# Expert retrieval routed in groups of two heads, sums 35 picks behind the dots, constants waited for one by one

## What was changed

Routing now works on a group of two heads, 32 picks, with 11 portions for each of 20 groups. Ahead of the first gather stands group 0 alone. Group 1 is routed within the first 16 dots, and from then on one group is routed in every 32 dots, with scores for one group at a time. The tanh and weight steps also go by 32 picks, so a sum comes 35 picks behind its dot, and VectorE's share of the last sums falls from every second of 64 to every second of 32. The first quarter of q and of keys is loaded on its own ahead of the rest, and each constant is waited for where it is first used. Score buffers are made smaller and doubled by group.

```diff
...
 
 SLOTS = 16
 DIAGS = 4
-HALF_PICKS = PICKS // 2
-LAG = HALF_PICKS + 3
-PORTIONS = 33
-BEST_PORTION = 25
+GROUP_HEADS = 2
+GROUP = GROUP_HEADS * TOPK
+IN_TILE = PICKS // GROUP
+GROUPS = TILES * IN_TILE
+LAG = GROUP + 3
+PORTIONS = 11
+BEST_PORTION = 7
+AHEAD = GROUP // 2
+
+
+def routed_after(n):
+
+    if n < AHEAD:
+        return PORTIONS + -(-PORTIONS * (n + 1) // AHEAD)
+    return min(PORTIONS * GROUPS, 2 * PORTIONS + PORTIONS * (n + 1 - AHEAD) // GROUP)
 
 
 def expert_turns():
 
 
     yield "scores", 0
+    yield "scores", 1
+    for p in range(PORTIONS):
+        yield "route", (0, p)
     yield "hidden", 0
     yield "shifted", 0
-    for p in range(PORTIONS):
-        yield "route", (0, p)
-    yield "scores", 1
+    routed = PORTIONS
     for n in range(TILES * PICKS + LAG):
-        i, k = n // PICKS, n % PICKS
+        i, k, g = n // PICKS, n % PICKS, n // GROUP
         if i < TILES:
             yield "dot", n
-        if k % HALF_PICKS == HALF_PICKS - 1 and i < TILES:
-            yield "cube", n // HALF_PICKS
+        if n % GROUP == GROUP - 1 and i < TILES:
+            yield "cube", g
         if k == PICKS - 1 and i + 1 < TILES:
             yield "shifted", i + 1
-        if n >= LAG - 2 and (n - LAG + 2) % HALF_PICKS == 0 and n < TILES * PICKS + HALF_PICKS:
-            yield "weights", (n - LAG + 2) // HALF_PICKS
+        if n >= LAG - 2 and (n - LAG + 2) % GROUP == 0 and n < TILES * PICKS + LAG - 2:
+            yield "weights", (n - LAG + 2) // GROUP
         if n >= LAG:
             yield "sum", n - LAG
-        if i + 1 < TILES:
-            if k % 3 == 1 and 1 <= k // 3 <= PORTIONS:
-                yield "route", (i + 1, k // 3 - 1)
-            if k == 90:
-                yield "hidden", i + 1
-            if k == 110 and i + 2 < TILES:
-                yield "scores", i + 2
+        if n % GROUP == AHEAD - 6 and g + 2 < GROUPS:
+            yield "scores", g + 2
+        if i < TILES:
+            while routed < routed_after(n):
+                yield "route", (routed // PORTIONS, routed % PORTIONS)
+                routed += 1
+        if k == 100 and i + 1 < TILES:
+            yield "hidden", i + 1
         if k == LAG + 4 and i:
             yield "mean", i - 1
         if k == LAG + 6 and i:
...
 
 def by_vector(v):
 
-    return v >= TILES * PICKS - HALF_PICKS and v % 2 == 0
+    return v >= TILES * PICKS - GROUP and v % 2 == 0
 
 
 def expert_stage(nc, e, l, s_rows):
...
                 def load_gate(i):
                     sp.dma_start(gate[:], e.MOD[i, 5 * D:6 * D].partition_broadcast(P)).then_inc(s.gate, 16)
 
-                load_q(0)
+                sp.dma_start(flat(q[:, 0:BLOCK]), rows(e.QH, 0)[:, 0:BLOCK * P]).then_inc(s.q0, 16)
+                sp.dma_start(ident[:], e.ident).then_inc(s.ident, 16)
+                sp.dma_start(keys[:, 0:BLOCK], e.keys_t[l][:, 0:BLOCK]).then_inc(s.keys0, 16)
+                sp.dma_start(flat(q[:, BLOCK:]), rows(e.QH, 0)[:, BLOCK * P:]).then_inc(s.q, 16)
+                sp.dma_start(keys[:, BLOCK:], e.keys_t[l][:, BLOCK:]).then_inc(s.keys, 16)
                 ld = Loads(sp, s.const)
-                ld(ident[:], e.ident)
-                ld(keys[:], e.keys_t[l])
+                ld(base[:], e.layer_base[l])
+                ld(iota[:], e.iota16)
                 load_x(0)
                 load_mod(0)
-                ld(base[:], e.layer_base[l])
-                ld(iota[:], e.iota16)
                 load_x(1)
                 load_gate(0)
-                ld(gamma[:], e.ln2_g[l].partition_broadcast(P))
-                ld(beta[:], e.ln2_b[l].partition_broadcast(P))
-                assert ld.n == N_CONST
-                sp.wait_ge(s.t, 4)
-                load_q(1)
+                sp.dma_start(gamma[:], e.ln2_g[l].partition_broadcast(P)).then_inc(s.affine, 16)
+                sp.dma_start(beta[:], e.ln2_b[l].partition_broadcast(P)).then_inc(s.affine, 16)
                 sp.wait_ge(s.h, 1)
                 load_mod(1)
-                sp.wait_ge(s.t, 8)
-                load_q(2)
+                sp.wait_ge(s.t, IN_TILE)
+                load_q(1)
...
-                    if kind == "dot" and n % PICKS == 0:
-                        pool.wait_ge(s.idx, tile_of(n) + 1)
+                    if kind == "dot" and n % GROUP == 0:
+                        pool.wait_ge(s.idx, n // GROUP + 1)
                     if turn >= SLOTS:
                         was, m = free[turn - SLOTS]
                         if was == "dot":
...
 
             @block.tensor
             def _(pe):
-                pe.wait_ge(s.const, 16 * N_CONST)
+                pe.wait_ge(s.ident, 16)
                 for kind, n in expert_turns():
                     if kind == "scores":
-                        pe.wait_ge(s.q, 16 * (n + 1))
-                        for b in range(4):
-                            if n or b:
-                                pe.wait_ge(s.qT, 4 * n + b)
-                            for c in range(4):
-                                tr = pe.transpose(pt[:, c * P:(c + 1) * P], q[:, 4 * b + c, :], ident[:])
-                            tr.then_inc(s.t, 1)
-                        for b in range(4):
-                            pe.wait_ge(s.qT, 4 * n + b + 1)
-                            if n or b:
-                                pe.wait_ge(s.sc, 4 * n + b)
-                            for c in range(4):
-                                mm = pe.matmul(ps[:, c * P:(c + 1) * P], qT[:, 4 * b + c, :],
-                                               keys[:, 4 * b + c, :], start=True, stop=True)
-                            mm.then_inc(s.mm, 1)
+                        i, b = n // IN_TILE, n % IN_TILE
+                        if n == 0:
+                            pe.wait_ge(s.q0, 16)
+                        else:
+                            pe.wait_ge(s.q, 16 * (i + 1))
+                            pe.wait_ge(s.qT, n)
+                        for c in range(BLOCK):
+                            tr = pe.transpose(pt[:, c * P:(c + 1) * P], q[:, BLOCK * b + c, :], ident[:])
+                        tr.then_inc(s.t, 1)
+                        pe.wait_ge(s.qT, n + 1)
+                        if n == 0:
+                            pe.wait_ge(s.keys0, 16)
+                        else:
+                            pe.wait_ge(s.keys, 16)
+                            pe.wait_ge(s.sc, n)
+                        for c in range(BLOCK):
+                            mm = pe.matmul(ps[:, c * P:(c + 1) * P], qT[:, c, :], keys[:, BLOCK * b + c, :],
+                                           start=True, stop=True)
+                        mm.then_inc(s.mm, 1)
                     elif kind == "sum" and not by_vector(n):
                         i, k = tile_of(n), n % PICKS
                         if k == 0 and i >= 2:
...
-                        i = n[0]
-                        act.wait_ge(s.best, i + 1)
-                        act.activation(ex[:, i % 2], best[:], ACT.Exp).then_inc(s.exp, 1)
+                        g = n[0]
+                        act.wait_ge(s.best, g + 1)
+                        act.activation(ex[:, g // IN_TILE % 2, heads_of(g)], best[:], ACT.Exp).then_inc(s.exp, 1)
...
-                def route(i):
-                    for b in range(HP):
-                        dve.wait_ge(s.sc, 4 * i + b // 4 + 1)
-                        top16(sc[:, b, :], left[:], sv[:, b, :], si[:, b, :])
+                def route(g):
+                    tile, here = g // IN_TILE, of_group(g)
+                    dve.wait_ge(s.sc, g + 1)
+                    for b in range(BLOCK):
+                        top16(sc[:, g % 2, b, :], left[:], sv[:, b, :], si[:, b, :])
                         yield
                     svh = sv[:].rearrange("p (h s) k -> p h s k", s=2)
                     step(dve.tensor_tensor(cand[:], svh[:, :, 0, :].unsqueeze(3).to_broadcast(wide16),
                                            svh[:, :, 1, :].unsqueeze(2).to_broadcast(wide16), ALU.add))
                     yield
-                    if i:
-                        dve.wait_ge(s.exp, i)
-                    for n in range(HEADS):
+                    if g:
+                        dve.wait_ge(s.exp, g)
+                    for n in range(GROUP_HEADS):
                         top16(flat(cand[:, n]), cleft[:], best[:, n, :], pos[:, n, :])
                         yield
                     step(dve.tensor_copy(tot[:, 0, :], best[:, :, 0]))
-                    dve.tensor_tensor(best[:], best[:], tot[:, 0, :].unsqueeze(2).to_broadcast([P, HEADS, TOPK]),
+                    dve.tensor_tensor(best[:], best[:], tot[:, 0, :].unsqueeze(2).to_broadcast([P, GROUP_HEADS, TOPK]),
                                       ALU.subtract).then_inc(s.best, 1)
                     posf = flat(pos[:])
                     step(dve.tensor_single_scalar(part[:, 0, :], posf, 4, ALU.logical_shift_right))
...
                     step(dve.tensor_copy(partf[:], part[:]))
```

(125 more changed lines are left out.)

## What the kernel has to compute

```python
qh = (xb @ wq).reshape(t, PEER_HEADS, 2, half).astype(jnp.float32)
s = jnp.einsum('thpd,hpnd->thpn', qh, keys)          # 8 heads x 2 halves x 128 keys
sv, si = lax.top_k(s, PEER_TOPK)                     # 16 of 128
cand = (sv[:, :, 0, :, None] + sv[:, :, 1, None, :]).reshape(t, PEER_HEADS, -1)
cidx = (si[:, :, 0, :, None] * PEER_NKEYS + si[:, :, 1, None, :]).reshape(t, PEER_HEADS, -1)
best, pos = lax.top_k(cand, PEER_TOPK)               # 16 of 256
e = jnp.take_along_axis(cidx, pos, -1)
g = jax.nn.softmax(best, -1)
act = jax.nn.gelu(jnp.einsum('thkd,td->thk', u_tab[e], xb).astype(jnp.float32))
return jnp.einsum('thk,thkd->td', (g * act).astype(xb.dtype), v_tab[e])
```

## Baseline

| | before |
|---|---|
| median of 3 runs | 9198.04 us |
| lowest and highest | 9194.07 and 9204.49 us |
| profiled execution, time | 9197.24 us |
| profiled execution, span | 9195.4 us |
| gathers by software-made descriptors | 1342.34 MB, 37.0% of 16 engines' span |
| DVE, PE, POOL busy | 56%, 75%, 39% of the span |

### Profiler output for the unedited kernel

The page is one execution under the profiler, slowest core; times in us unless marked ns, Lnnn a source line. Parts: engine busy times, 40 slices in busy tenths (PEclk is TensorE's granted clock), DMA queues, the critical chain, the costliest instruction groups (busy, mean ns, idle before and its releaser), DMA issues. The chain is left out here.

```text
span 9195.4 us, 80768 instructions
## 1 busy us (share of the span) xinstructions
PE 6883.3 (75%) x29482; PEld 4471.9 (49%) x29482; DVE 5144.9 (56%) x7797; ACT 1684.4 (18%) x3290; POOL 3559.9 (39%) x2894
## 2 busy tenths in 40 slices
PE   6989558788771777777769895587888717777776
PEld 2878448778341223222238783487883513222222
DVE  3532657553557676675435326565535476766754
ACT  0013134311110111111100132243112101111111
POOL 1320512100213777777614205111002137777776
PEclk8989779988885999999989897798878859999999
DMA  4331531121425999999943224311214269999999
GB/s 177 119 107 57 182 137 44 50 58 33 184 82 209 383 409 400 402 409 409 374 168 129 96 64 176 137 47 47 60 56 167 75 228 385 410 406 401 410 409 360
DMA packets 705833, 1943.91 MB, mean 211 GB/s; under 512 B 135157, under 2 KB 210550, under 8 KB 700922
## 3 DMA queue, kind: packets, MB, share of 16 engines
q0 software_dynamic: 368640, 1342.34, 37.0%
q1 hardware_dynamic: 336810, 596.59, 18.4%
HBM read 1798.87 MB, written 146.12 MB: 212 GB/s over the span
## 5 line engine op out<-in xcount | busy, mean ns | idle before, releaser
L659 PE MATMUL expert_acc<-expert_row,expert_diag 128*128 128x512 f32 x4864 | 2377.9, 618 | 962.5 <-DMA expert_row<-in_peer_v,expert_idx 624.0
L780 DVE CUSTOM_DVE_ANT_0 expert_junk<-expert_row,expert_h 128x1024 f32<-128x1024 f32 x1280 | 1552.6, 1221 | 1052.5 <-DMA expert_row<-in_peer_u,expert_idx 1030.2
L659 PEld LDWEIGHTS expert_acc<-expert_row,expert_diag 128*128 128x128 f32 x4864 | 852.1, 192 | 2482.9 <-issue 1178.3
L626 POOL DMA_INDIRECT expert_row<-in_peer_u,expert_idx x1280 | 1229.8, 961 | 716.9 <-issue 336.1
L626 POOL DMA_INDIRECT expert_row<-in_peer_v,expert_idx x1280 | 1241.4, 970 | 471.5 <-issue 293.5
L361 POOL TENSOR_TENSOR proj_wl<-proj_w,proj_wh 128x2048 fp32r<-128x2048 f32 (+1 forms) x80 | 444.8, 5560 | 1192.8 <-DVE proj_wh L405 1192.8
L693 ACT ACTIVATE expert_diag<-expert_ident,expert_wt 128x128 f32<-128x128 f32 x1216 | 472.2, 399 | 2179.6 <-PE expert_acc L659 2099.5
L1146 PE MATMUL mcols_ps<-mcols_w,hidden_hT 128*128 128x256 f32 x2560 | 614.3, 395 | 129.4 <-ACT mcols_o L1155 111.1
L336 PE MATMUL proj_ps<-proj_wl,proj_hT 128*128 128x512 f32 (+1 forms) x1600 | 634.6, 397 | 54.9 <-issue 49.0
L336 PE MATMUL proj_ps<-proj_wh,proj_hT 128*128 128x512 f32 (+1 forms) x1600 | 630.9, 394 | 0.0
L336 PE MATMUL proj_ps<-proj_wh,proj_hTl 128*128 128x512 f32 (+1 forms) x1600 | 630.3, 394 | 0.0
(11 more groups left out here) (456 smaller groups left out, 10086.3 us busy)
## 6 DMA issues: line engine op xcount, KB each, us to landing
proj_w<-in_w_in SPq DMA_DIRECT2D x30, 2048.0 KB, 9.8
mod_w<-in_w_mod SPq DMA_DIRECT2D x24, 2048.0 KB, 7.8
mcols_w<-in_w_in SPq DMA_DIRECT2D x32, 1024.0 KB, 6.5
scratch_PR<-proj_o SPq DMA_DIRECT2D x30, 1024.0 KB, 5.3
rprep_xs<-scratch_PR SPq DMA_DIRECT2D x30, 928.0 KB, 12.4
gprep_xs<-scratch_PR SPq DMA_DIRECT2D x30, 768.0 KB, 8.8
scratch_RQ<-rprep_res SPq DMA_DIRECT2D x10, 2304.0 KB, 7.0
rw_x<-scratch_RQ SPq DMA_DIRECT2D x40, 512.0 KB, 7.2
```

What stands on the lines that cost most here:

```text
L626: pool.indirect_dma_start(out=slot(kind, n), out_offset=None, in_=e.peer_u if kind == "dot" else e.peer_v, in_offset=bass.IndirectOffsetOn ...
L659: mm = pe.matmul(acc[:, i % 2, c, :], diag[:, done % DIAGS, :], slot("sum", n)[:, c * CHUNK:(c + 1) * CHUNK], start=(k == 0), stop=(k == P ...
L780: dve.tensor_tensor_reduce(junk[:, n % 2], slot("dot", n), flat(h[:]), 1.0, 0.0, ALU.mult, ALU.add, hid[:, k:k + 1]).then_inc(s.dot, 1)
```

## Expected

Gathers on full DMA engines at 409 GB/s were taken to bound the expert stage; a 63 us earlier first gather plus 5 us behind it gave 68 us a layer, 136 us in two: 9062 us, range 9032 to 9100 us.

## On the chip

The edit saved 1.6% of the run time.

The changed kernel takes 9043.49 us (median of 4 runs, 9037.74 to 9052.52) against 9199.47 us for the kernel before in its 4 runs, a ratio of 0.9837 with a 95% interval of 0.9822 to 0.9852: 156 us less. In a later set of runs beside the kernel before the medians were 9042.17 and 9185.58 us, 143 us apart, and the ratio was 0.9842 (0.9826 to 0.9859).

The account below looks back on a forecast made before the run.

Parts of the forecast that it names:

- The steady part: Expert stage with full DMA engines: 1280 gathers of 0.52 MB, some 1640 us in each layer, would stay.
- The opening: Time before the first gather of the expert stage: the first gather would start about 63 us earlier.
- the searches for the best 16 of 128: Half-head searches ahead of the first gather: a quarter of 29.1 us would remain, 21.9 us less.
- The searches over the candidates, with their small steps: Eight head searches ahead of the first gather, 21.7 us: 15 us would come off.
- The sum that makes the candidates and the six steps that look up their indices: Ahead of the first gather: 2.3 us each at 2048 elements would become 0.7 us at 512, 11 us less.
- Between the first transpose and the first search: Scores ahead of the first gather: made for one group instead of four, 5 us less.
- the wait for constants: Start of the expert stage: the wait for all constants, 12.4 us, would give perhaps 10 us.
- Behind the first gather: Early dots: about 20 us of transfers lost, but 35 dots instead of 67 before the mixed part; 5 us gain.
- routing beside the first 16 dots: VectorE shared by 16 dots and group 1's routing: 38 us for 16 gathers, losing about 20 us of transfers.
- No stall at the boundaries: Mixed part: 2.56 us of transfers and 1.8 us of VectorE per pick, so no stall expected at group boundaries.
- The strongest way to a slower kernel: Late routing stalls gathers at all 40 group boundaries, 5 us each: 200 us against 136, 9262 us; chance of slower 0.05.
- The forecast margin: Mixed part: each group is routed about nine picks before its gathers are issued.

## Review

### Why the prediction was right

**The main cause.** The kernel is 156 us faster (143 us in a later set of runs) mainly because the gathers, which bound the expert stage at about 410 GB/s, start 68 us sooner in each of two layers: 27 us after the first load of the stage instead of 95. These two openings are 136 of the 145 us that the two expert stages lost. With the whole of tile 0 routed ahead of the first gather again, and nothing else undone, the kernel took 9135.9 us against 9042.2 us, 94 us more. With the joint wait for constants put back alone, a stage grew by 16 us, with the opening at 43 us. An early first gather is not enough by itself: with the whole of tile 0 routed ahead of the dots, but the first 16 gathers still issued as early as in the changed kernel, the ring filled up, GpSimd stood still for 43 us, and the two stages took 55 us more.

**The steady part.** The time in which full DMA engines move the gathers was forecast to stay, as the bytes are the same. It nearly did: 1342.34 MB in both, and from the first to the last gather 1684.5 us against 1690.3 us in the second layer.

**The opening.** This is the time from a stage's first load to its first gather. 63 us less were forecast and 68.0 measured. By the chains of waits of the second layer, the searches for the best 16 of 128 went from 29.1 us for 16 of them to 7.0 for four, 22.1 less (forecast 21.9). The searches over the candidates, with their small steps, went from 21.7 to 6.2 us, 15.5 less (forecast 15). The sum that makes the candidates and the six steps that look up their indices take 0.70 us each at 512 elements, 11 us less in all (forecast 11). Between the first transpose and the first search it is 4.9 us instead of 9.2, 4.3 less (forecast 5). The mis-sized term is the wait for constants: 10 us were forecast, taken off the 12.4 us of the last load's own wait in the chain. But the wait spans the issue of all loads too. From the first load to the first transpose it was 18.1 us and is 3.3, which is 14.8 us less.

**Behind the first gather.** A gain of 5 us a layer was forecast, and 5.8 us came in the second and 3.3 us in the first. The forecast that routing beside the first 16 dots loses some 20 us was somewhat high: 15 us of transfers are lost in the first 100 us against 410 GB/s, 3 to 4 of them in the first window, as the stream starts, and with no routing beside the early dots the gathers take 12 us less (1672.5 against 1684.5). It named the wrong dots, though. During the first 40 us the rate is up to 410 GB/s, since 16 gathers can be issued without any dot, and the dip comes behind them. And the small sum hides larger parts, so that its size was met is partly luck. The loss in the first 300 us shrank by 20 us. The shorter lag is the largest share: with sums 67 picks behind put back alone a stage took 12 us longer, 11 of them between the gathers. But 2 MB of loads (q and modulation of tile 1) that used to go under the routing now compete with the gathers, 5 us by 409 GB/s. Behind the first 300 us the changed kernel loses 14 us against 410 GB/s where the kernel before loses 8. These last two are read from traces and were not tried apart.

**A part that the forecast didn't name.** Scores are now made for one group at a time, and that too bears on the gathers. In the kernel before, TensorE made the scores of a whole tile in one piece while sums were due, ring slots stayed taken, and GpSimd stood still:

```profile
7705.81 0.93 POOL L626 DMA_INDIRECT expert_row<-in_peer_u,expert_idx  x1 [0.30 <-issue]
7716.38 0.94 POOL L626 DMA_INDIRECT expert_row<-in_peer_v,expert_idx  x1 [9.63 <-PE expert_acc L659]
```

It did so three times in the second layer, for 9.6, 8.6 and 5.6 us, and the rate fell to 322 GB/s from 7702 to 7722 us. In the second layer of the changed kernel GpSimd never waits for more than 4.2 us behind the first gather. No run puts the scores of a whole tile back alone, so what this is worth is open.

**No stall at the boundaries.** The strongest way to a slower kernel that was named was that each group's picks come too late for its gathers, at 40 boundaries. The instructions that write or read the pick indices in the changed kernel show how often GpSimd waited for them (us, times):

```profile
  DVE expert_idx L763: 141.8, 2
```

Twice in the whole program, once in each layer, for the very first gather. The forecast margin, each group routed about nine picks before its gathers are issued, was enough.

**What the prediction lacked.** It had no term for the stages that the diff leaves alone. They differ by 15 us in the pair of profiles and by 7 us with a later profile of the changed kernel (5568.7 against 5553.9 and 5561.4 us outside the expert stages), and even the part ahead of the first expert stage varies from 2773 to 2785 us between kernels that are the same there. So 145 to 147 us of the difference are the change's own, beside 136 forecast. The rest of the 156 us is within what the kernel before varies by itself: its medians in three sets of runs were 9199.5, 9177.2 and 9185.6 us. What makes it vary is open.

### What to carry to other kernels

When a stage is bound by transfers, look first for the time before the first of them, and split the work that makes their addresses so that only the first share stands in front; how many transfers can be issued before any result is consumed is also a cushion, and it works only if the consumer follows before it runs out. Work moved out of the opening lands beside the first consumers: here 59 us were taken out by splitting the routing and 12 came back. A lag between the dots and the sums that need their weights cost 12 us a layer here while routing shared VectorE with the dots, and nothing without it (1671.8 against 1672.5 us), so measure it together with what shares that engine.

### What the runs showed of the hardware

The issue of a gather on GpSimd, 0.94 us as a rule, was often stretched when a wide elementwise VectorE instruction with two inputs ran beside it. The longest, in the timeline of the kernel before:

```profile
8218.90 2.29 DVE L717 TENSOR_TENSOR expert_cand<-expert_sv 128x2048 f32<-128x2048 f32 x1
8218.97 3.03 POOL L626 DMA_INDIRECT expert_row<-in_peer_u,expert_idx  x1 [0.30 <-issue]
```

The issue takes 3.03 us, nearly the 0.94 us and the 2.29 us one after the other. In the changed kernel these routing instructions take 0.70 us, and the longest issue is 1.63 us for a dot's gather and 1.96 us for a sum's, the latter beside the 1.23 us addition of beta, which has 1024 elements (least, median and largest ns):

```profile
L639 POOL DMA_INDIRECT expert_row<-in_peer_u,expert_idx x1280: 932/937/1631, 2806.2 to 8942.8; - x183
L639 POOL DMA_INDIRECT expert_row<-in_peer_v,expert_idx x1280: 932/937/1957, 2858.3 to 8992.4; - x183
L795 DVE CUSTOM_DVE_ANT_0 expert_junk<-expert_row,expert_h x1280: 1212/1221/1223, 2810.6 to 8961.9; 128x1024 f32<-128x1024 f32 x183
```

The Trainium skill, page "SBUF — State Buffer", section "SBUF: two separate sides", states that VectorE and GpSimd have a pair of ports in common, which is locked for a whole instruction, and that a VectorE instruction with two SBUF inputs takes it against a GpSimd one that reads SBUF. The stretched issues agree with that, the dots do not: a dot reads two SBUF tiles as well, about 1800 of the 2560 issues in the kernel before ran mostly beside one, and they stayed at a mean of 0.94 us, while no dot of the changed kernel took more than 1.223 us. Beside the 2.28 us reductions of the kernel before, which have one input, the issues stayed at 0.94 us too. The cost was small: the mean issue fell from 961 and 970 ns to 944 and 955 ns, and no run tells whether that moved the time.

The gathers of 0.52 MB ran at 409 to 410 GB/s on this one core for hundreds of microseconds. The Trainium skill, page "DMA: Bandwidth & Descriptors", section "Measured (HBM→SBUF, 128 partitions, SWDGE, issued from GpSimd)", has 341 GB/s for 1 MB and 425 GB/s for 16 MB in one DMA; a stream of many in flight lies near the second here.
